# Prologue and first attention of a hybrid decoder layer placed in one program, and the sample group's side work placed in the third tile's FFN

## What was changed

The first program is dissolved. Its steps become helpers of each engine's one program, and `front` is one list for PE and ACT that holds both the prologue's steps and tile 0's norm, projection and score work; no meeting of all engines lies between. SBUF buffers of the prologue are laid over main buffers that are not in use yet. Rows of `xp` are cast to bf16 on DVE and turned (transposed) in bf16, one PSUM bank for all eight blocks. C tables stay on GpSimd and the phasor and decay tables move there from DVE. The casts of weight blocks 0 to 5 are issued first thing; 6 to 13 go between B and C parts, 14 to 23 after the tables, 24 to 35 between tile 0's row norms. The previous block's keys are projected with the cast q/k/v weights, and the separate `w_kv` and `w_glu` loads go. The sample rows' projection, attention and S5 step move to tile 2's O, F and Dn; tile 0 has no sample rows, and tile 0's V2 reads the WB table from SBUF.

```diff
-        order = []
-        for x in range(SMP + 1):
-            if x == 0:
-                order.append(("T", 0))
-            if x < SMP:
-                order.append(("T", x + 1))
-            order.append(("kv0", 0) if x == KV0 else ("U", x))
...
-        order += [("usT", 0), ("V", 0), ("V", 1), ("B", 3), ("V", 2), ("kv0T", 0), ("K", 0), ("K", 1), ("V", 3), ("K", 2), ("Vs", 0), ("K", 3)]
-        order += [("Ys", 0), ("Zs", 0), ("Gs", 0)]
+        front = []
+        for x in range(NXP):
+            if x == 0:
+                front.append(("T", 0))
+            if x + 1 < NXP:
+                front.append(("T", x + 1))
+            front.append(("U", x))
+            if x == 7:
+                front += [("uTp", i) for i in range(4)]
+            if x == 12:
+                front.append(("B", 0))
+        front += [("XT", KEY0), ("uTp", 4), ("uTp", 5), ("XT", (0, 0)), ("uTp", 6), ("uTp", 7), ("XT", (0, 1)), ("B", 1), ("XT", (0, 2)), ("XT", (0, 3)),
+                  ("kv0", 0), ("Q", (0, 0)), ("kv0T", 0), ("Q", (0, 1)), ("QT", (0, 0)), ("K", 0), ("Q", (0, 2)), ("QT", (0, 1)), ("K", 1), ("Q", (0, 3)), ("QT", (0, 2)),
+                  ("B", 2), ("V", 0), ("QT", (0, 3)), ("K", 2), ("V", 1), ("U2", 0), ("U2", 1), ("U2", 2), ("U2", 3), ("B", 3), ("uT2", 0), ("uT2", 1), ("K", 3), ("V", 2), ("V", 3)]
...
-        with nc.Block() as block:
-            block.vector(ssm_dve)
-            block.gpsimd(ssm_pool)
-            block.scalar(ssm_act)
-            block.sync(ssm_sp)
-            block.tensor(ssm_pe)
...
+            def x_cast(x):                       # DVE
+                e.wait_ge(S["x_in%d" % (x % 5)], 16 * (x // 5 + 1))
+                if x >= 2:
+                    ps_full(e, ("xt", x - 2))
+                e.tensor_copy(out=xb[x % 2], in_=xst[x % 5]).then_inc(S["xb"], 1)
...
+                for k in range(8):               # PE
+                    ins = e.transpose(out=pt[:, k * 128:(k + 1) * 128], in_=xb[x % 2][:, k * 128:(k + 1) * 128], identity=identb[:])
-                        ins = e.transpose(out=ps[:, k * 128:k * 128 + rows], in_=xst[x % 5][0:rows, kc * 128:(kc + 1) * 128], identity=identf[0:rows, 0:rows])
...
             # POOL
+            for n in range(6):
+                cast(e, n)
             e.memset(KD[:, :, 0:7, :], 0.0).then_inc(S["zeros"], 1)
             e.wait_ge(S["powers"], mark.powers)
             e.wait_ge(S["disc"], mark.bb)
-            b_part(0)
-            cast(e, 0); cast(e, 1)
...
-            for q in range(4):
+            for q in (0, 2):
+                b_part(q)
+                cast(e, 6 + 2 * q); cast(e, 7 + 2 * q)
+                b_part(q + 1)
+                cast(e, 8 + 2 * q); cast(e, 9 + 2 * q)
                 c_part(q)
-                for n in range(6 + 3 * q, 9 + 3 * q):
-                    cast(e, n)
-            for j in range(4):
-                e.dma_start(out=xs_f[j], in_=xo[j * 128:j * 128 + 128, :]).then_inc(S["xa_in%d" % j], 16)
-            for n in range(18, 24):
+                c_part(q + 1)
+            e.wait_ge(S["phasor0"], 2)
+            for n in (1, 2, 4, 8, 16, 32):
+                phasor(n)
+            e.tensor_copy(out=Rtab, in_=R8.unsqueeze(2).broadcast_to([128, 16, 64])).then_inc(S["table"], 1)
...
+            for n in range(14, 24):
                 cast(e, n)
...
-            for n in range(24, 32):
-                cast(e, n)
+            pro_pool(e)
             for j in range(4):
                 row_norm(j, 0)
                 row_norm(j, 1)
...
-                if j == 1:
-                    for n in range(32, 36):
-                        cast(e, n)
+                for n in range(24 + 3 * j, 27 + 3 * j):
+                    cast(e, n)
...
         def main_sp(e):
+            pro_sp(e)
             for n, key in enumerate(wkeys):
-                if n == 11:
+                if n == 3:
+                    own_x(e)
+                    ps_full(e, "kv0")
+                elif n == 5:
+                    pro_sp_tables(e)             # kd, wd, tt and wb tables to DRAM
+                elif key == ("wb", 1, 0):
+                    e.wait_ge(S["wb_out"], 32)
...
         # PE, F(ti)
                         if ft == 4:
                             for i in range(4):
                                 s5_u(ti + 1, i)
+                            if ti == 2:
+                                sample_u()
...
         # PE, Dn(ti)
+                            if (ti, hf, fgp) == (2, 0, 0):
+                                sample_scores()
+                            elif (ti, hf, fgp) == (2, 0, 2):
+                                sample_turn()
+                            elif (hf, fgp) == (1, 0):
                                 s5_y(ti + 1, 0)
                                 s5_y(ti + 1, 1)
+                                if ti == 2:
+                                    sample_weighted()
+                                    sample_y()
...
-            for key in first_attn(0):
-                turned(("XT",) + key, rows_at(key))
...
-                else:
-                    sample_scores()
...
-                if j == 1:
-                    key_turn()
```

More of the change, by code:

```diff
@@ L153, in carve, with carve_at @@
             return v
+        def carve_at(start, end, *shapes):
+            apos["o"] = start
+            out = [carve(*s) for s in shapes]
+            assert apos["o"] <= end, (apos["o"], end)
+            return out
         def nfd(g):
@@ L292, in build @@
[L292 to L298, removed]
+        end_xs = apos["o"]
@@ new lines, in build @@
+        (LQR, LQI, k1, k2, k3, lamr, lami, ldt, dtv, are, aim, mag, cr, ci, t1, t2, t3, den_, nr, cfr, cfi) = [carve([128, 16]) for _ in range(21)]
+        assert apos["o"] <= end_pro, (apos["o"], end_pro)
+        ssv = [st2[:, i:i + 1] for i in range(17)]
+        wu_f, = carve_at(at_pro + 4096, at_pro + 8192, ([128, 8, 512],))
+        xnT = carve_at(at_ring3, at_ring3 + 1024, ([128, 8, 128], BF16), ([128, 8, 128], BF16))
+        U, = carve_at(at_ring3 + 2048, at_ring3 + 4096, ([128, 32, 8, 16], BF16))
@@ new lines, in build @@
+        ph1, ph2 = carve_at(at_h2, end_h2, ([128, 16, 32],), ([128, 16, 32],))
+        B1, B2, BPR, BPI = carve_at(at_s, end_s, *[([128, 4, 16, 16],)] * 4)
+        va, vb, vc, vd, bR, bI = carve_at(at_s, end_s, *[([128, 4, 4, 32],)] * 6)
+        sem("xa_in0", "xa_in1", "xa_in2", "xa_in3", "ahead_in", "g1_in", "param_in", "const_in", "late_in", "wu_in", *["cast%d" % i for i in range(14)], "win_out", "h0_in", *["x_in%d" % i for i in range(5)], "wu_s",
+            "disc", "disc_act", "powers", "cparts", "bparts", "bdiag", "phasor", "weights", "phasor0", "table", "wb", "wd", "zeros", "kd_copy", "kd_out", "wb_out", "tt_out", "wd_out",
+            "sq", "rms", "rinv", "xb", "xT", "u", "uTp", "carry", "rot",
+            "kv0", "kv0_rope", "kv0_tok", "kv0_out", "h0b", "smp", "smp_out", "h_out")
@@ L722, in ssm_dve, with steps_while_loading @@
-            glu_out_smp()
-            mark.disc_end = count["disc"]
-        def ssm_act(e):
+                e.wait_ge(S["carry"], count["carry"])
+            def steps_while_loading():
+                discretise()
+                x_cast(0)
+                with_norm()
+                root_inverse(0)
+                discretise_rest()
+                x_cast(1)
+                powers(1)
+                root_inverse(1)
+                x_cast(2)
+                powers(2); powers(4)
+                root_inverse(2)
+                x_cast(3)
+                powers(8)
+                negated()
+                root_inverse(3)
+                x_cast(4)
+                b_bar()
+                root_inverse(4)
+                for x in range(5, NXP):
+                    x_cast(x)
+                    if x == 5:
+                        phasor_start()
+                    elif x == 6:
+                        b_diag()
+                    elif x == 7:
+                        weights(1)
+                    elif x == 8:
+                        weights(2)
+                    elif x == 9:
+                        weights(4)
+                    elif x == 10:
+                        weights(8)
+                    elif x == 12:
+                        weights(16)
+                    root_inverse(x)
@@ new lines, in pro_act, with pro_pe, proj, kv0_proj @@
+            P.begin = begin
+            P.squares = squares
+            P.xT_out = xT_out
+            P.u_out = u_out
+            P.uT_out = uT_out
+            P.wb_out = wb_out
+            P.k_out = k_out
+            P.key0_T_out = key0_T_out
+            P.kv0 = kv0
+            P.kv0_tok = kv0_tok
+            P.kv0_tail = kv0_tail
+            return P
+        def pro_pe(e):
+            P = Bag()
+            def xT(x):
+                pt = pt_open(e, ("xt", x))
+                if x == 0:
+                    e.wait_ge(S["const_in"], 48)
+                e.wait_ge(S["xb"], x + 1)
+                for k in range(8):
```

(190 more changed lines are left out.)

1091 lines of the change are left out of this document (453 added, 638 removed).

## What the kernel has to compute

```python
def hybrid_layer(x, pos, attend, h0_re, h0_im, ...):      # DEPTH = 1
    h = rms_norm(x, norm1_g)                              # D_MODEL = 1024
    proj = h @ w_in                                       # q 512 | k 128 | v 128 | u 512 | gates 2048
    q, k = rope_partial(q, pos), rope_partial(k, pos)
    attn_out, k_state, v_state = attend(q, k, v, attn_sinks)       # window 128, sinks
    ssm_out, hr, hi = s5_branch(u, h0_re, h0_im, ...)     # diagonal complex scan, gelu, GLU
    merged = (sigmoid(gates[..., :1024] + b) * (attn_out @ w_branch_attn)
              + sigmoid(gates[..., 1024:] + b) * (ssm_out @ w_branch_ssm))
    x = x + merged @ w_out
    h2 = rms_norm(x, norm2_g)
    x = x + (silu(h2 @ w_ffn_gate) * (h2 @ w_ffn_up)) @ w_ffn_down     # D_FF = 2816
    return x, k_state, v_state, hr, hi

# prompt group: x (4, 4096, 1024), fresh state; sample group: x (128, 1, 1024) with a
# 128-key window and an S5 state per row; both through the same weights, then rms_norm.
```

## Where the time went without the edit

| what | value |
|---|---|
| time, median of 3 runs | 1357.62 us (1352.65 to 1375.32) |
| profiled execution: its time / its span | 1353.39 us / 1351.8 us |
| spans of the 8 cores | 1334.7 to 1351.8 us |
| PE / PEld / DVE / ACT / POOL busy | 77% / 44% / 53% / 36% / 16% |
| chain that ended last, by engine | PE 59%, DVE 7%, issue 5%, ACT 5%, DMA 4% |
| mean granted TensorE clock, slowest core | 0.877 |

### Profiler output for the unedited kernel

The page is one execution under the profiler, slowest core; times in us unless marked ns, Lnnn a source line. Parts: engine busy times, 40 slices in busy tenths (PEclk is TensorE's granted clock), DMA queues, the critical chain, the costliest instruction groups (busy, mean ns, idle before and its releaser), DMA issues.

```text
span 1351.8 us, 23212 instructions; the slowest of 8 cores (1334.7 to 1351.8 us)
## 1 busy us (share of the span) xinstructions
PE 1034.4 (77%) x7262; PEld 592.5 (44%) x7262; DVE 711.4 (53%) x1418; ACT 492.7 (36%) x1038; POOL 212.0 (16%) x204
## 2 busy tenths in 40 slices
PE   3666300185475699989899999989999997969995
PEld 2334200072232265534346554434655445738842
DVE  5885802024751444677655457665545775444433
ACT  4644100344452163620536452153645214332202
POOL 0548930201401001210010121010012101000000
PEclk9878555586687899999899998989999998999998
DMA  8643899698599935675483436555434364514421
GB/s 240 144 69 49 100 107 177 149 174 172 84 203 194 226 129 152 163 186 181 173 279 134 132 119 183 190 179 203 145 126 144 103 207 156 205 63 157 144 91 65
DMA packets 62758, 206.08 MB, mean 152 GB/s; under 512 B 18096, under 2 KB 19792, under 8 KB 61488
## 3 DMA queue, kind: packets, MB, share of 16 engines
q1 hardware_dynamic: 49120, 146.60, 33.5%
q0 software_dynamic: 13520, 57.99, 25.1%
HBM read 223.74 MB, written 43.19 MB: 197 GB/s over the span
## 4 chain that ended last, share of the span: by engine, by line
PE 59%; DVE 7%; issue 5%; ACT 5%; DMA 4%; POOL 0%; DVEq 0%; ACTq 0%; POOLq 0%; SPq 0%
PE ps L2323 21%; PE ps L2284 10%; PE ps L2365 8%; DMA arena<-wcast 4%; PE ps L2301 4%; PE vv L2097 3%; PE ps L2349 2%; PE vv L2204 2%; ACT arena L1886 1%; ACT arena L2035 1%; PE vv L2182 1%; PE vv L2116 1%; PE ps L2204 1%; DVE arena L1459 1%; DVE arena L1503 1%
## 5 line engine op out<-in xcount | busy, mean ns | idle before, releaser
L2323 PE MATMUL ps<-arena 128*128 128x512 bf16 (+1 forms) x1760 | 319.3, 342 | 0.7 <-ACT arena L1982 0.7
L2323 PEld LDWEIGHTS ps<-arena 128*128 128x128 bf16 x1760 | 171.6, 99 | 134.2 <-issue 10.3
L2284 PE MATMUL ps<-arena 128*128 128x512 bf16 (+1 forms) x800 | 158.4, 357 | 36.5 <-DMA arena<-wcast 18.8
L2365 PE MATMUL ps<-arena 128*128 128x512 bf16 (+1 forms) x638 | 139.9, 379 | 0.0
L2284 PEld LDWEIGHTS ps<-arena 128*128 128x128 bf16 x800 | 81.2, 102 | 107.3 <-issue 51.5
L1367 POOL TENSOR_TENSOR arena<-arena 128x1024 bf16<-128x1024 f32 x32 | 60.5, 1892 | 374.6 <-DVE arena L1516 374.6
L1702 DVE SCALAR_TENSOR_TENSOR arena<-arena,ps 128x512 f32<-128x512 f32 (+1 forms) x110 | 64.1, 583 | 100.7 <-ACT arena L2008 98.7
L2008 ACT ACTIVATE arena<-ps 128x512 f32<-128x512 f32 (+1 forms) x110 | 56.7, 515 | 163.4 <-PE ps L2323 161.1
L1002 POOL TENSOR_TENSOR arena<-arena 128x1024 f32<-128x1024 f32 (+1 forms) x48 | 85.8, 1787 | 75.3 <-DVE arena L453 34.9
L1706 DVE TENSOR_TENSOR arena<-ps,arena 128x512 bf16<-128x512 f32 (+1 forms) x110 | 64.7, 588 | 58.5 <-PE ps L2323 50.0
L2365 PEld LDWEIGHTS ps<-arena 128*128 128x128 bf16 (+1 forms) x638 | 61.6, 98 | 75.0 <-issue 2.1
(11 more groups left out here) (269 smaller groups left out, 1532.9 us busy)
## 6 DMA issues: line engine op xcount, KB each, us to landing
arena<-wcast SPq DMA_DIRECT2D x240, 512.0 KB, 4.6
wcast<-wst POOLq DMA_DIRECT2D x54, 512.0 KB, 20.4
arena<-xo POOLq DMA_DIRECT2D x32, 512.0 KB, 9.1
y<-arena POOLq DMA_DIRECT2D x16, 512.0 KB, 3.1
arena<-xp SPq DMA_DIRECT2D x14, 512.0 KB, 3.9
arena<-w_u SPq DMA_DIRECT2D x1, 2048.0 KB, 12.9
wcast<-arena SPq DMA_DIRECT2D x4, 512.0 KB, 20.2
arena<-wcast SPq DMA_DIRECT2D x8, 256.0 KB, 4.0
```

The lines of the kernel that those rows point to most:

```text
L2284: ins = e.matmul(ps[:, 0:n], lhsT=w[:, kc, dc], rhs=x[:, kc, c0:c0 + n], start=(kc == 0), stop=(kc == nk - 1))
L2323: ins = e.matmul(ps[:, 0:n], lhsT=w[:, kc, ff * 128:(ff + 1) * 128], rhs=h2T[:, kc, lc:lc + n], start=(kc == 0), stop=(kc == 7))
L2365: ins = e.matmul(ps[0:rows, :], lhsT=hT[:, fgp * 8 + kc, j * 128:j * 128 + rows], rhs=wd[kc // 4][:, kc % 4, :], start=(kc == 0), stop=(kc ...
```

## Timing with the edit

The kernel now needs 1.2% more time.

The changed kernel takes 1373.32 us (median of 4 runs, 1363.90 to 1385.68) against 1355.80 us before (median of 4): the ratio is 1.0116, 95% interval 1.0065 to 1.0167. It is slower, by about 1.2%, which lies within 2%. The profiled execution took 1367.47 us, its span was 1365.9 us, and the 8 cores lay between 1352.1 and 1365.9 us.

A forecast was written before the change was run, and what follows sets the result against it. PE was taken to hardly compute from 160 to 262 us and to bound the later tiles. 1357.6 - 80 + 10 + 15 = 1302.6, less perhaps 5 in the prologue: 1298 us, range 1265 to 1332.

The forecast's parts named there:

- shorter waits in the prologue: Prologue: less waiting for DMA and PSUM may give 5 us more, bringing 1302.6 us to 1298 us.
- The late casts: Casts 14 to 23 leave after the tables, so M(0) starts with more DMA work undone: 10 us lost.
- the way to a slower kernel: Later casts behind GpSimd's tables idle the DMA engines, tile 0's FFN starves, tile 2 pays for samples: 1365 us; slower 0.04.
- The gap that disappears: 160 to 262 us, where PE hardly computes: about 20 of 102 us remain, M(0) starts some 80 us sooner.
- What held M(0) before: Kernel before, M(0): already held twice by weights, for 36.18 and 22.46 us.
- The sample work: Tile 2, where PE is the limit: 10 us of matmuls and projections, 5 us of PE waits on DVE and ACT.
- What nothing later takes back: After M(0): the 70 us gained up to its end stay, since PE bounds the later tiles.
- bf16 turning: Turning in bf16: gives a few us only where DVE is not the limit; none counted.

## Review

### Why the prediction was wrong

The prediction was 1298 us: 1357.6 less 80 us (tile 0 starts sooner), plus 10 us (weights late), plus 15 us (sample work in tile 2), less 5 us for shorter waits in the prologue. Measured was a ratio of 1.0116, slower by about 16 us.

**The main cause.** The ten weight casts 14 to 23 stand in GpSimd's instruction list behind all its table work and leave at 229.9 us. Until then the DMA engines are less than half busy for 80 us (share 0.37 and 0.30 from 120 to 200 us), and from 240 us they are full (0.95 to 1.06 up to 440 us) with the casts and the weight loads beside them: the weight loads issued from 195 to 345 us landed a median of 70.6 us after their issue. PE then waits 82.2 us for the weight ring, against 29.6 in the kernel before. With casts 6 to 23 spread over the table work and nothing else changed, the kernel took 0.9754 of the time before, instead of 1.0116; the loads landed in 17.2 us, the waits fell to 17.6 us and M(0) started 42 us sooner. That is more than the whole slowdown.

**The late casts.** Said: they leave behind the tables, which costs 10 us. The mechanism was seen and even named as the way to a slower kernel (1365 us), but given 10 us and 4 chances in 100. This is the step that failed: a term of the sum, set at 10 us, which measured 39.9 us at O(0) (430.5 less 390.6 us, with the casts spread). It could have been sized better. The kernel before moved casts at a DMA share of 0.97 to 0.99 from 160 to 240 us, and the change takes none of them away. From 120 to 240 us the share fell from 0.54, 0.99 and 0.97 to 0.37, 0.30 and 0.60, 49 us of DMA engine time ((2.50 - 1.27) x 40) not used; from 240 to 440 us the changed kernel used 28 us more than the one before. I took the time won on PE and did not ask what the DMA engines would be given in it.

**The gap that disappears.** Said: 102 us without work go, some 20 remain, M(0) starts 80 us sooner. The dead stretch and the meeting did go, but M(0) started 26.8 us sooner (386.4 to 359.6 us). Besides the late casts, the first 40 us were wrong: 5 us less waiting was counted for the prologue, and there was more. With six casts issued first, the last S5 parameter landed after 32.0 us instead of 3.6, GpSimd's first table part began at 68.0 us, not 36.5, and PE's first turn of a block at 47.9 us, not 19.5. With the later casts spread, holding these six back as well brought O(0) 15.3 us sooner. The late casts also delayed more than M(0), where I had looked for them: the loads for tile 0's own S5 step made PE wait 22.5 and 14.8 us.

**The 80 us were there.** With casts 0 to 5 behind the first table wait and casts 14 to 23 spread, M(0) started 85.0 us sooner than before (301.4 us), O(0) 87.8 us sooner, and the time was 0.9647 of before (0.9611 to 0.9683, from two executions), in spite of a tile 2 as dear as in the changed kernel (268.0 us). Of these 87.8 us the late casts take 39.9 and the casts at the front 15.3, which leaves the 32.6 us by which the changed kernel reached O(0) sooner.

**What held M(0) before.** Said: weights held it twice, for 36.18 and 22.46 us. These were times of transfers, one into M(0) and one into O(0), and PE worked during part of them. It stood idle for weights for 18.8 us in M(0) and 10.8 us at O(0); in the changed kernel for 31.2 and 13.7 us.

**The sample work.** Said: 10 us of matmuls and 5 us of waits. Measured: tile 2 takes 32.8 us more, 8.9 in M(2) (60.9 against 52.0 us), 3 in O(2), 7 in the FFN up and 13.8 in the down projection (61.6 against 47.8). Both terms were too small by half. Tile 2 of the slowest core (start and end, length, PE busy, PEld, DVE, ACT, POOL, clock, DMA share, GB/s), before and after:

```profile
886.70:1120.30 233.60, 221.36 (x1430) 113.72 (x1429) 139.66 (x248) 98.58 (x208) 20.52 (x18) 0.98 0.46 156
```

```profile
867.30:1131.10 263.80, 241.47 (x1797) 126.48 (x1796) 152.84 (x277) 111.06 (x228) 28.37 (x29) 0.95 0.46 145
```

PE is busy 20.1 us more, with 367 more matmuls and a clock of 0.95 instead of 0.98, and idle 10.1 us more. Putting the square of the sample rows behind M(2)'s last gate took 9.9 us off the tile. Cutting the softmax to 4 of 128 keys took 4 us off the down projection. Some 19 us of the 32.8 are touched by neither: most of it is PE's own added work in O(2), the FFN and the down projection, which no run took apart.

**What nothing later takes back.** Said, and nearly right for tile 1: -32.6 us at O(0), -28.6 at M(1), -27.3 at M(2). Tile 3 took some 5 us more than before (236.8 us to the end against 231.5), which was not in the sum and is not explained.

**bf16 turning.** Given no gain. Not tested alone, so no run here shows what it is worth. It did tie PE's first turn to a cast on DVE, behind the first S5 steps, which is how the late parameter reached PE.

### What to carry to other kernels

When a merge closes a stretch in which compute engines idle, ask which transfers ran in it: here casts moved through most of the dead 100 us of the kernel before, and a merge gains only what the DMA engines can move sooner as well. On an engine that both computes and issues transfers, the place of the issues among the computing is a schedule of its own: two to four transfers after each piece kept the DMA engines busy and let small table writes through, six at the front held up the parameters, and ten at once gave 1.0116 of the time before behind the tables and 1.0102 ahead of the last of them. Small side work moved into a stage that PE bounds costs twice: by its own matmuls (here 20 us of PE's time) and by the in-order waits that it plants on ACT and DVE (here 10 us).

### What the runs showed of the hardware

- A small transfer beside large ones of another queue is slow in landing and in issue. One load of 128 KB took 3.6 us without casts beside it and 32.0 us beside six; two writes of 120 KB landed after 2.1 us or, beside ten casts, after 42.5 us. Sixteen writes of 64 KB were issued in 10.87 us or, with those ten and three more casts issued before them, in 66.24 us, so the SP queue itself stood still, and the loads behind it with it. The Trainium skill, "DMA: Bandwidth & Descriptors" (Issuing engines are not separate DMA queues), states that transfers issued from different engines run on the same 16 DMA engines and interleave; the traces agree, by these numbers.
- The granted TensorE clock sat at 0.50, its lower level of 1.2 GHz, from 240 to 320 us in the changed kernel, where PE was busy 20.35 and 8.52 of 40 us, and was back at 1.00 from 480 us, where PE was busy 40.00 of 40 us. The sparse first attention thus ran at half speed: with the casts spread, PE was busy 19.63 and 20.51 us there and the clock was 0.50 and 0.52.
- In the changed kernel the cores lie further apart in the stretch that DMA bounds than at the end: O(0) began between 422 and 448 us on the 8 cores, whose spans differ by 13.8 us. In the kernel before both spreads were alike, 16.4 and 17.1 us.
